# Sums of tokens kept in memory and a gate chain moved into the first delta head

**Trace summary.** The page is one execution under the profiler, slowest core; times in us unless marked ns, Lnnn a source line. Parts: engine busy times, 40 slices in busy tenths (PEclk is TensorE's granted clock), DMA queues, the critical chain, the costliest instruction groups (busy, mean ns, idle before and its releaser), DMA issues. The chain is left out here.

```text
span 4272.0 us, 65060 instructions
## 1 busy us (share of the span) xinstructions
PE 3863.8 (90%) x25639; PEld 2920.0 (68%) x25639; DVE 1987.7 (47%) x4362; ACT 1027.5 (24%) x1785; POOL 1210.2 (28%) x592
## 2 busy tenths in 40 slices
PE   5889889988899999798999999999999998898887
PEld 4687777867687777454777878787878884434443
DVE  4776767776423333223443443535253445444442
ACT  3232433323212211111323232323222232000111
POOL 2504215051154444002615243332525230000000
PEclk7999999999899999899999999999999998899897
DMA  6002010020436337410101010101021025888886
GB/s 202 0 6 46 6 46 1 8 44 6 125 96 199 118 82 257 139 64 33 49 23 40 20 40 21 40 23 46 17 63 39 24 100 180 272 302 300 283 285 236
DMA packets 260203, 414.81 MB, mean 97 GB/s; under 512 B 20937, under 2 KB 157006, under 8 KB 255162
## 3 DMA queue, kind: packets, MB, share of 16 engines
q1 hardware_dynamic: 200222, 213.45, 17.2%
q10 hardware_dynamic: 48528, 152.06, 10.5%
q0 software_dynamic: 11152, 45.13, 3.0%
HBM read 345.97 MB, written 131.60 MB: 112 GB/s over the span
## 5 line engine op out<-in xcount | busy, mean ns | idle before, releaser
L497 PE MATMUL ps<-xT,big 128*128 128x260 f32 x2688 | 644.3, 389 | 43.0 <-POOL wmixA L511 12.2
L497 PEld LDWEIGHTS ps<-xT,big 128*128 128x128 f32 x2688 | 518.3, 194 | 134.4 <-issue 18.0
L532 POOL TENSOR_TENSOR rstd<-xT,rstd 128x1040 f32<-128x1040 f32 x96 | 230.7, 2404 | 768.1 <-PE ps L497 768.1
L2493 PE MATMUL ps<-o_words,big 128*128 128x512 f32 x512 | 287.4, 649 | 25.6 <-DVE xT L2647 14.0
L522 POOL TENSOR_TENSOR rstd<-xT 128x1040 f32<-128x1040 f32 x96 | 229.3, 2389 | 254.3 <-PE ps L497 254.2
L1960 PE MATMUL ps<-vtok,wt 128*128 128x128 f32 x1696 | 238.7, 281 | 34.9 <-DVE wt L2121 34.5
L524 POOL TENSOR_TENSOR rstd<-xT,rstd 128x1040 f32<-128x1040 f32 x96 | 261.9, 2728 | 7.5
L1669 PE MATMUL ps<-big,wout 128*128 128x416 f32 x640 | 227.3, 517 | 18.8 <-DMA big<-scr_o 18.8
L1960 PEld LDWEIGHTS ps<-vtok,wt 128*128 128x128 f32 x1696 | 210.2, 192 | 48.6 <-DVE wt L2121 47.8
L497 PE MATMUL ps<-rstd,wmix 128*128 128x260 f32 x1024 | 240.0, 384 | 0.0
L2590 DVE STREAM_TRANSPOSE big<-rstd 128x512 f32<-128x512 f32 x312 | 207.6, 692 | 59.2 <-DMA rstd<-in_cache_fox_k 49.5
(11 more groups left out here) (500 smaller groups left out, 7433.1 us busy)
## 6 DMA issues: line engine op xcount, KB each, us to landing
rstd<-in_cache_fox_k SPq DMA_DIRECT2D x256, 256.0 KB, 4.2
vring<-in_cache_fox_v ACTq DMA_DIRECT2D x240, 256.0 KB, 4.8
out_win_k_sample<-in_cache_win_k ACTq DMA_DIRECT2D x8, 4088.0 KB, 28.8
out_win_v_sample<-in_cache_win_v ACTq DMA_DIRECT2D x8, 4088.0 KB, 41.2
big<-in_w_in_odd SPq DMA_DIRECT2D x32, 512.0 KB, 6.8
o_words<-scr_o POOLq DMA_DIRECT2D x8, 2048.0 KB, 11.3
rstd<-in_cache_win_k SPq DMA_DIRECT2D x56, 256.0 KB, 5.9
vring<-in_cache_win_v ACTq DMA_DIRECT2D x52, 256.0 KB, 5.3
```

The source lines that it names most:

```text
L497: last = pe.matmul(bank[:, 0:GW], a[:, j, :], b[:, j, :], start=(j == 0 and i < 4), stop=(j == 3), skip_group_check=(i > 3))
L532: pool.tensor_tensor(mix.ta, k.xT[:, high, t1], mix.ta, ALU.subtract).then_inc(s["t_mixed"], 1)
L2493: last = pe.matmul(k.ps[7], wout[:, unit, j, :], o[:, j, :], start=(j == 0), stop=(j == KT - 1))
```

**Starting point.**

| | us |
|---|---|
| median of 3 timed runs | 4276.91 (4266.95 to 4278.58) |
| profiled execution, its own time | 4273.89 |
| its span in the profile | 4272.0 |
| TensorE busy in the span | 3863.8 (90%) |
| VectorE busy | 1987.7 (47%) |
| GpSimd busy | 1210.2 (28%) |
| TensorE, two products of one group at full clock (16 entries of the trace) | 3.67 |
| TensorE busy from 80 to 160 us (two stretches of 40) | 28.74 and 32.60, granted clock 0.76 and 0.86 |

**Task.**

```python
h = rms_norm(x, norm_g)
aq, ak, av, az, ab, aa, bq, bk, bv, bg = split_cols(h @ w_in, EVEN_SPLITS)
qkv, conv_new = causal_conv(jnp.concatenate([aq, ak, av], -1), conv_buf, conv_w)
aq, ak, av = split_cols(jax.nn.silu(qkv), (W_A, W_A, W_A))
...
beta = jax.nn.sigmoid(ab.astype(F32))
g = -jnp.exp(a_log.astype(F32)) * jax.nn.softplus((aa + dt_bias).astype(F32))
o_a, s_delta_new = gated_delta_chunked(aq, ak, av, g, beta, s_delta)
o_a = rms_norm(o_a, a_norm).reshape(b, L, W_A) * jax.nn.silu(az)
```

**Patch.** The sums and differences of token blocks are formed by GpSimd once, in the first four groups of the first head, stored to memory (`sums_kept`), and read back into the three buffers by SyncE for every later group. The third one has a buffer of its own (`third`). GpSimd then does only the sums of weights. The projection onto the gate columns is split into strips between the turning of the token tiles, the rest of the gate and decay chain becomes `gate_step` calls in the first four groups of the first head, and the scaling of token group 0 moves from the opening to the first head. In the first head the convolutions of q and k are collected in groups 3 and 4, and the last convolution of v goes, in every head, behind the first steps of the recurrence.

```diff
-            sp.wait_ge(s["rows_kept"], 1)
-            sp.dma_start(io.scr_g[:, 0:T].rearrange("h (t p) -> t h p", p=P), g_rows[0:TILES * H, :]).then_inc(s["stored"], 16)
-            sp.dma_start(io.scr_g[:, T:NT], g_rows[TILES * H:, 0:TS]).then_inc(s["stored"], 16)
             sp.wait_ge(s["vec_loaded"], 16 * len(vectors))
-            sp.wait_ge(s["stored"], 32)
             sp.wait_ge(s["w_loaded"], 64)
...
+            def gate_strip(n):
+                pe.wait_ge(s["gw_scaled"], 1)
+                for copied in ("left_copied", "right_copied"):
+                    pe.wait_ge(s[copied], 4 * n + 4)
+                for j in range(KT):
+                    pe.matmul(k.ps[4][32 * n:32 * n + 32, :], gw[:, j, :], k.xT[:, j, n * 512:(n + 1) * 512], start=(j == 0), stop=(j == KT - 1))
+
             pe.wait_ge(s["const_loaded"], 16)
             for t in range(TILES + 1):
                 n = width(t)
+                if t % 4 == 2 and t > 4:
+                    gate_strip(t // 4 - 1)
                 pe.wait_ge(x_loaded[t % SLOTS], 16 * (t // SLOTS + 1))
...
+            gate_strip(3)
             pe.wait_ge(s["left_copied"], TILES + 1)
             pe.wait_ge(s["right_copied"], TILES + 1)
-            for j in range(KT):
-                for n in range(4):
-                    pe.matmul(k.ps[4][32 * n:32 * n + 32, :], gw[:, j, :], k.xT[:, j, n * 512:(n + 1) * 512], start=(j == 0), stop=(j == KT - 1))
             for j in range(KT):
...
-            pe.wait_ge(s["gates_kept"], 2)
-            for n in range(4):
-                last = pe.transpose(k.ps[6][:, n * P:(n + 1) * P], grow[:, n * P:(n + 1) * P], k.c("ident"))
-            pe.transpose(k.ps[5][0:TS, 0:32], grow_s, k.c("ident")[0:32, 0:32]).then_inc(s["gates_turned"], 1)
-            pe.wait_ge(s["decay"], 1)
-            pe.wait_ge(s["rstd_kept"], 5)
-            pe.matmul(k.ps[4][:, 0:TILES * H], until, g[:, :, 0:TILES].rearrange("p h t -> p t h"), start=True, stop=True)
-            pe.matmul(k.ps[5][0:TS, 64:64 + H], k.c("s_prefix")[0:TS, :], g[0:TS, :, TILES], start=True, stop=True).then_inc(s["summed"], 1)
-            pe.wait_ge(s["kept"], 1)
-            pe.transpose(k.ps[7][0:(TILES + 1) * H, 0:P], by_tile.rearrange("p t h -> p (t h)"), k.c("ident")).then_inc(s["rows_ready"], 1)
 
...
-            dve.wait_ge(s["rstd_kept"], 5)
-            dve.wait_ge(k.x_sent[0], 16)
-            scale_tokens(dve, k, 0, k.x_ready)
...
+            dve.wait_ge(s["gates_made"], 1)
+            dve.tensor_copy(gates.grow, k.ps[4])
+            dve.tensor_copy(gates.grow_s, k.ps[5][0:32, 0:TS])
...
-        if pair == n == 0:
-            pe.wait_ge(s["w_mixed"], 8 * u + 1)
+        if pair == n == 0 and u:
...
-        pe.wait_ge(s["t_mixed"], 3 * g + 1)
+        pe.wait_ge(*mix.sum_ready(s, g, 0))
...
+        if mix.stored(g):
+            if g:
+                pool.wait_ge(s["made"], STEPS * g)
+            pool.wait_ge(s["w_mixed"], 4 * q + 3)
+            pool.tensor_tensor(mix.s4, w[:, high, f1], mix.s2, ALU.subtract).then_inc(s["w_mixed"], 1)
+    if mix.stored(g):
+        return
...
-        pool.wait_ge(s["made"], STEPS * (g - 1) + 6)
+        pool.wait_ge(s["made"], STEPS * (g - 1) + (3 if mix.sent else 6))
+        if mix.sent:
+            pool.wait_ge(mix.sent[0], 16 * g)
     pool.tensor_tensor(mix.ta, k.xT[:, low, t2], k.xT[:, low, t1], ALU.add).then_inc(s["t_mixed"], 1)
     pool.wait_ge(s["t_mixed"], 3 * g + 1)
+    if g and mix.sent:
+        pool.wait_ge(s["made"], STEPS * (g - 1) + 4)
+        pool.wait_ge(mix.sent[1], 16 * g)
     pool.tensor_tensor(mix.tb, k.xT[:, high, t2], mix.ta, ALU.subtract).then_inc(s["t_mixed"], 1)
     if n == 0:
         if g:
             pool.wait_ge(s["made"], STEPS * g)
         pool.wait_ge(s["w_mixed"], 4 * q + 3)
         pool.tensor_tensor(mix.s4, w[:, high, f1], mix.s2, ALU.subtract).then_inc(s["w_mixed"], 1)
-    pool.wait_ge(s["made"], STEPS * g + 3)
-    pool.wait_ge(s["t_mixed"], 3 * g + 2)
-    pool.tensor_tensor(mix.ta, k.xT[:, high, t1], mix.ta, ALU.subtract).then_inc(s["t_mixed"], 1)
+    if mix.sent:
+        if g:
+            pool.wait_ge(s["made"], STEPS * (g - 1) + 6)
+            pool.wait_ge(mix.sent[2], 16 * g)
+    else:
+        pool.wait_ge(s["made"], STEPS * g + 3)
+        pool.wait_ge(s["t_mixed"], 3 * g + 2)
+    pool.tensor_tensor(mix.tc, k.xT[:, high, t1], mix.ta, ALU.subtract).then_inc(s["t_mixed"], 1)
 
 
...
+    def stored(self, g):
+        return self.sent is not None and g >= NG
+
+    def sum_ready(self, s, g, i):
+
+        if self.stored(g):
+            return self.back[i], 16 * (g - NG + 1)
+        return s["t_mixed"], 3 * g + i + 1
 
...
+            def sum_load(g, i):
+
+
+                h, n = g // LAST, g % NG
+                if g < 2 * NG:
+                    sp.wait_ge(mix.sent[i], 16 * (n + 1))
+                sp.wait_ge(s["made"], STEPS * (g - 1) + (3, 4, 6)[i])
+                sp.dma_start(sums[i], k.sums_kept[n, i]).then_inc(mix.back[i], 16)
+
+            for n in range(NG):
+                for i in range(3):
+                    sp.wait_ge(s["t_mixed"], 3 * n + i + 1)
+                    sp.dma_start(k.sums_kept[n, i], sums[i]).then_inc(mix.sent[i], 16)
+            for i in range(3):
+                sum_load(NG, i)
+            sp.wait_ge(s["rows_kept"], 1)
+            sp.dma_start(io.scr_g[:, 0:T].rearrange("h (t p) -> t h p", p=P), gates.g_rows[0:TILES * H, :]).then_inc(s["g_sent"], 16)
+            sp.dma_start(io.scr_g[:, T:NT], gates.g_rows[TILES * H:, 0:TS]).then_inc(s["g_sent"], 16)
...
+                for g in range(1 if h else NG + 1, LAST):
+                    for i in range(3):
+                        sum_load(LAST * h + g, i)
...
+                if h + 1 < H:
+                    sp.wait_ge(s["o_made"], base(h, "o_made") + TILES)
+                    for i in range(2):
+                        sum_load(LAST * (h + 1), i)
+                    sp.wait_ge(s["um_ready"], base(h, "um_ready") + 1)
+                    sum_load(LAST * (h + 1), 2)
...
-                    pool.wait_ge(s["o_made"], base(h - 1, "o_made") + TILES)
...
+            def gate_step(g, i):
+
+                if (g, i) == (0, 1):
+                    for n in range(4):
+                        pe.transpose(k.ps[2][:, n * P:(n + 1) * P], gates.grow[:, n * P:(n + 1) * P], k.c("ident"))
+                    pe.transpose(k.ps[3][0:TS, 0:32], gates.grow_s, k.c("ident")[0:32, 0:32]).then_inc(s["gates_turned"], 1)
+                if (g, i) == (2, 1):
+                    pe.wait_ge(s["decay"], 1)
+                    pe.matmul(k.ps[4][:, 0:TILES * H], gates.until, gates.g[:, :, 0:TILES].rearrange("p h t -> p t h"), start=True, stop=True)
+                    pe.matmul(k.ps[5][0:TS, 64:64 + H], k.c("s_prefix")[0:TS, :], gates.g[0:TS, :, TILES], start=True, stop=True).then_inc(s["summed"], 1)
+                if (g, i) == (3, 1):
+                    pe.wait_ge(s["kept"], 1)
+                    pe.transpose(k.ps[2][0:(TILES + 1) * H, 0:P], gates.by_tile.rearrange("p t h -> p (t h)"), k.c("ident")).then_inc(s["rows_ready"], 1)
+
...
-                turn_conv(2)
+                        if h == 0:
+                            gate_step(g, i)
...
+                    if gi == 0:
+                        turn_conv(2)
...
+                def gate_step(g):
+
+                    z, logit, rcol = gates.z, gates.logit, gates.rcol
+                    if g == 0:
+                        dve.wait_ge(s["gates_turned"], 1)
+                        dve.tensor_tensor(logit[:, :, 0:TILES].rearrange("p r (s c) -> p r s c", c=4),
+                                          k.ps[2].rearrange("p (c s r) -> p r s c", c=4, s=4)[:, 0:2 * H],
+                                          repeat(rcol[:, 0:TILES].rearrange("p (s c) -> p s c", c=4), 1, 2 * H), ALU.mult)
+                        d.after(dve.tensor_scalar(logit[0:TS, :, TILES], k.ps[3][0:TS, 0:2 * H], rcol[0:TS, TILES:], None, ALU.mult))
+                        dve.tensor_tensor(z, logit[:, H:, :], repeat(gates.heads[:, 1, :], 2, TILES + 1), ALU.add).then_inc(s["logits"], 1)
+                    if g == 1:
+                        dve.wait_ge(s["tanh_done"], 1)
+                        dve.tensor_scalar(k.gate_cols[:, 0, :, :], logit[:, 0:H, :], 0.5, 0.5, ALU.mult, ALU.add)
+                        dve.wait_ge(s["decay_act"], 3)
+                        d.after(dve.tensor_scalar(z, z, 0.0, None, ALU.max))
+                        d.after(dve.tensor_tensor(z, z, gates.soft, ALU.add))
+                        d.after(dve.tensor_tensor(gates.g, z, repeat(gates.heads[:, 0, :], 2, TILES + 1), ALU.mult))
+                        dve.tensor_scalar(gates.g, gates.g, -1.0, None, ALU.mult).then_inc(s["decay"], 1)
+                    if g == 2:
+                        dve.wait_ge(s["summed"], 1)
+                        dve.tensor_copy(gates.by_tile[:, 0:TILES, :], k.ps[4][:, 0:TILES * H].rearrange("p (t h) -> p t h", h=H))
```

(127 more changed lines are left out.)

**Effect.** Run time went down by 0.81%.

The changed kernel takes 4239.07 us (median, 4235.56 to 4243.91), the kernel before 4275.24 us beside it. The ratio is 0.9919, 95% interval 0.9901 to 0.9937: faster by 0.8%. The span of the profiled execution is 4242.1 us.

A forecast was written before the change was run, and what follows sets the result against it. The prediction took TensorE to set the time where the change acts, the rest of a head's projection being its waits. Savings of 3 + 20 + 12 + 3 = 38 us gave 4239 us, range 4212 to 4264.

The forecast's parts named there:

- the first head: First head's projection: convolutions leaving groups 1 and 2 and a better clock were to save 20 us.
- the opening: Before the first product: shortening it was to save 3 us, less than the gate chain is long.
- the start of the recurrence: Moving v's last convolution along VectorE's same chain was to save 3 us of a 12.4 us wait.
- the later heads: Later heads: VectorE beside an idle GpSimd was to lose most of 13 us of waits, 12 us saved in all.
- The step that failed: Opening: SyncE hands out the four token copies until 61.5 us, 7.5 us before the old chain's last store.
- a better clock: First head: a better filled TensorE should hold its clock better, perhaps 9 us.
- the 11 counted: First head: some 15 us of waits go from groups 1 and 2, some 4 come back in groups 3 and 4.
- The reads: Stored sums should land on time: buffers free 11 us ahead, 512 KB landing in 6.8 us, here 520 KB.
- The rival: A group's three reads hinder one another: 3 us in each of 28 groups, 84 us, 4323 us; chance of slower 0.05.

**Why the prediction was right in its total and wrong in three of its terms.**

**The main cause.** The kernel is faster because GpSimd no longer makes three passes over the tokens in 28 of 32 groups and so no longer slows VectorE. With the sums read from memory but the same passes made by GpSimd into a buffer that nobody reads, the kernel took 4288.53 us instead of 4239.07, slower than the 4273.89 of the kernel before beside it; with the sums formed each time it took 4287.97. The four projections take 508.1 us before, 452.4 changed and 503.9 with the idle passes put back. That the sums come early brings next to nothing. VectorE's operations on SBUF data alone are the ones that suffer: the scaling of q by its norm took 2.32 us alone and 4.45 beside a pass of 2.40, and the first step of a convolution, with one tensor input, 0.50 us on average beside a nearly idle GpSimd and 0.87 before. Those that read PSUM do not suffer (0.42 us in both).

The Trainium skill's page "SBUF — State Buffer" (section "SBUF: two separate sides") says that VectorE and GpSimd share one pair of ports, an exclusive lock that whichever starts first holds for its whole instruction: a GpSimd operation, or a VectorE operation in a two-port mode or with two SBUF inputs (the latter only against a GpSimd operation that reads SBUF). The trace agrees: the scaling of q, with two SBUF inputs, started 0.14 us after a pass of 2.40 us and took 2.13 us longer than alone, about what was left of the pass, and operations with an input in PSUM lose nothing. Whether the first step of a convolution runs in a two-port mode, no run shows.

**The total.** 4239 us were forecast and 4239.07 measured. That the two agree so closely is luck: the first head, the opening and the start of the recurrence missed the forecast by 23 us on the one side, the later heads by 29 on the other.

**The opening: 3 us saved were forecast, 6.8 lost.** The step that failed was to leave the gate strips (the projection onto the gate columns, cut into four) out of the sum. It assumed that SyncE hands out the copies of the tokens until 61.5 us as before; they ended at 75.0, since the strips between the token tiles held up the turning and with it the loads. A strip alone takes 7.05 us where all four, alternating, had taken 9.98. With the strips back in one piece, and the rest of the gate chain still in the first head, the first product started at 73.14 us instead of 85.59, 5.6 us earlier than the 78.77 before: there the counted gain is, and more.

**The first head: 20 us forecast, 14.7 measured.** The forecast had three waits of about 7.3 us from VectorE's first groups, 11 us of waits saved by moving convolutions out of groups 1 and 2, and 9 us from a better clock. The kernel before has only two such waits (7.23 and 7.39 us; all five for the adding up of products are 21.8). The saving came out as sized: TensorE's time out of work in its projection fell from 25.7 to 14.9 us (145.34 less 119.60 busy, 130.69 less 115.84), 10.9 against the 11 counted. The clock did not: it rose from 0.88 to 0.93, and TensorE's busy time fell by 3.8 us. Nor do the moved convolutions save this alone. With them moved as in the changed kernel, but GpSimd's passes put back in the last four groups, the first head took 144.24 us, against 145.34 before and 130.69 changed: 13.6 of the 14.7 us hang on GpSimd's silence in those groups.

**The later heads: 12 us forecast, 41.0 measured.** The mechanism, VectorE in time beside an idle GpSimd, was right and the size was not. I had counted one wait, for the adding up of the products, at 13 us, most of which was to go, and a few us at the heads' starts. That wait was 15.6 us and went whole, but TensorE's idle time in the three projections fell by 28.6 us (30.8 to 2.2), since most of its waits for ScalarE's copies, for VectorE's other additions and for GpSimd went too, and its busy time fell by another 12.4 us at a clock of 0.99 to 1.00 instead of 0.94 to 0.98. The other waits and the clock were not in the sum. What one slow engine costs is read from the stretch against its wait-free length, not from one line of the waits.

**The recurrence's start: 3 us saved were forecast, 5.2 lost.** The forecast was that moving the last convolution of v behind the recurrence's first steps would save a little of a wait of 12.4 us. That the convolution only moves along VectorE's chain was right, that this is harmless was not. With the convolution put back at the end of the projection, the stretch from the last product to the second group took 117.4 us for four heads instead of 126.9, and the kernel 4224.78 us. A third of the 9.6 us is that the wait ends earlier (0.8 us per head); the rest lies behind the wait, where in the second head TensorE ran at a granted clock of 0.92, and of 1.00 with the convolution put back.

**The reads: on time, as forecast, but not free.** They landed in 4.3 and 3.6 us (medians) against the 11 us that a buffer is free ahead, and in the second head's projection TensorE's one wait was 1.4 us for ScalarE. The rival, that the reads hinder one another and cost 3 us in each of 28 groups, did not come about. What they do cost is one wait of 2.9 us for the weights of the fourth head, whose transfers landed up to 26.5 us after their issue instead of 21.2. All four kernels that read the sums have this wait (2.7 to 3.1 us), the two that do not read them have none.

**What stays open.** The lead was 40.3 us at the end of the delta heads and 29.9 us at the end of the two profiled executions (36.2 between the medians). The last stage (from the first product of the last head on), the same in all six kernels profiled, took between 897 and 909 us, 901.2 before and 909.0 after; I take this for scatter, and no run tested it. Of the 14.3 us between the medians of the changed kernel and of the one with the convolution put back, 9.6 are accounted for.

**What to carry to other kernels.**

Passes of GpSimd over SBUF data cost VectorE time even when nobody waits for GpSimd: to see it, compare one VectorE operation's mean with GpSimd working and idle, and a stage's length with its wait-free length. Work moved ahead "into a wait" must be costed as it runs there, alone and in its new order, and for what it holds up behind it. Moving an operation along the chain that it already stands on does not hide it, and can move the low clock that follows a wait onto products that nothing covers.

**What the runs showed of the hardware.**

- Four matmuls with 32 columns of weights each, to four different quarters of the PSUM partitions, overlap when they alternate: 64 entries took 8.60 and 9.98 us, 16 of one quarter alone 7.05. The first two include stretches at a granted clock of 0.55 and 0.50; at 1.00 four alternating entries start every 0.43 us, as often as one of a quarter alone, so there the four overlap fully. The Trainium skill's page "TensorE: Matmul & The Clock Gate" (section "Part 3: Packing small matmuls — row/col tiling") says that matmuls on different column tiles of the array run concurrently and gives 2.38 times for three of 32 columns; four strips of 7.05 us against 9.98 and 8.60 are 2.8 and 3.3 times here, and 4 times at a clock of 1.00, so the trace agrees that they run concurrently; three columns no run here shows.
- After waits of 5.91 and 2.90 us TensorE's granted clock was 0.54 over the next 4 us and 0.50 over the next 1.84 us, at or near its lower level of 1.2 GHz; behind a wait of 1.34 us it was 1.00, the level of 2.4 GHz, and four entries of the same shape took 0.60 instead of 1.06 us.
